# A hybrid diffusion step with expert retrieval: the dot products' second operand in PSUM, mixer products in two shared banks

**Trace summary.** One profiled execution on the slowest core, in us unless ns is written; L12 is line 12 of the kernel. 1 busy time (PEld: TensorE's weight loads), 2 busy tenths in 40 slices (PEclk: granted clock), 3 DMA queues, 4 the chain that ended last, 5 costly groups with the idle time before them and its releaser, 6 DMA issues.

```text
span 2739.7 us, 24107 instructions
## 1 busy us (share of the span) xinstructions
PE 2194.1 (80%) x7331; PEld 1137.6 (42%) x7331; DVE 1556.0 (57%) x3943; ACT 655.4 (24%) x1655; POOL 1724.1 (63%) x1585
## 2 busy tenths in 40 slices
PE   5875999977778887688886799998778877677776
PEld 3653655543433442243442365555343433222222
DVE  0026556675566777544555665667566688544444
ACT  1222225322112112122321222532212112111111
POOL 3005565656566766777777566666657777777775
PEclk9768999999999999999999899999999999999999
DMA  9847998989899999999999799899989999999997
GB/s 313 261 153 262 375 391 301 337 299 386 291 394 395 393 378 397 350 399 401 375 384 377 292 389 388 306 323 327 334 299 355 351 364 342 366 352 405 407 407 308
DMA packets 359635, 954.02 MB, mean 348 GB/s; under 512 B 29248, under 2 KB 159572, under 8 KB 359380
## 3 DMA queue, kind: packets, MB, share of 16 engines
q0 software_dynamic: 222976, 810.02, 78.5%
q1 hardware_dynamic: 99348, 98.60, 10.8%
q10 hardware_dynamic: 37184, 43.86, 4.8%
HBM read 950.00 MB, written 2.36 MB: 348 GB/s over the span
## 4 chain that ended last, share of the span: by engine, by line
PE 38%; DMA 22%; POOL 19%; DVE 11%; issue 8%; ACT 2%; ACTq 0%; SPq 0%; DVEq 0%; POOLq 0%
PE ps L1361 19%; DMA v_rows<-in_peer_v_dram,idx 11%; DMA u_rows<-in_peer_u_dram,idx 10%; POOL v_rows L467 10%; POOL u_rows L460 9%; PE ps L1131 5%; DVE u_rows L1027 5%; PE ps L1180 3%; PE ps L1312 2%; PE ps L1175 1%; PE ps L1110 1%; PE ps L1258 1%; PE ps L1284 1%; DMA ring<-in_w_ada_dram 1%; DMA ring<-in_w_in_dram 1%
## 5 line engine op out<-in xcount | busy, mean ns | idle before, releaser
L1361 PE MATMUL ps<-v_rows,diag 128*128 128x512 f32 x3072 | 1521.9, 629 | 425.6 <-DMA v_rows<-in_peer_v_dram,idx 237.6
L1027 DVE CUSTOM_DVE_ANT_0 u_rows<-u_rows,h 128x1024 f32<-128x1024 f32 x768 | 940.8, 1227 | 929.1 <-DMA u_rows<-in_peer_u_dram,idx 922.1
L460 POOL DMA_INDIRECT u_rows<-in_peer_u_dram,idx x768 | 879.5, 1145 | 449.7 <-issue 228.5
L467 POOL DMA_INDIRECT v_rows<-in_peer_v_dram,idx x768 | 821.1, 1069 | 519.5 <-PE ps L1361 353.2
L1361 PEld LDWEIGHTS ps<-v_rows,diag 128*128 128x128 f32 x3072 | 566.7, 198 | 1210.0 <-issue 929.8
L749 ACT ACTIVATE diag<-ident,weight 128x128 f32<-128x128 f32 x768 | 245.3, 390 | 534.3 <-DVE weight L1035 532.1
L743 ACT ACTIVATE gelu<-dots 128x4 f32<-128x4 f32 x192 | 39.4, 205 | 927.7 <-DVE dots L1027 924.9
L1131 PE MATMUL ps<-hT,q_tile 128*128 128x128 f32 (+1 forms) x1024 | 181.0, 330 | 0.0
L1131 PEld LDWEIGHTS ps<-hT,q_tile 128*128 128x128 f32 x1024 | 161.2, 194 | 35.9 <-issue 23.3
L1180 PE MATMUL ps<-ring,hT 128*128 128x256 f32 x480 | 116.6, 399 | 7.5 <-DMA ring<-in_w_in_dram 4.3
L1180 PEld LDWEIGHTS ps<-ring,hT 128*128 128x128 f32 x480 | 96.5, 202 | 35.8 <-issue 17.2
(11 more groups left out here) (176 smaller groups left out, 1394.3 us busy)
## 6 DMA issues: line engine op xcount, KB each, us to landing
ring<-in_w_ada_dram SPq DMA_DIRECT2D x48, 1024.0 KB, 14.8
q_tile<-in_peer_wq_dram ACTq DMA_DIRECT2D x32, 1024.0 KB, 13.1
ring<-in_w_in_dram SPq DMA_DIRECT2D x28, 1024.0 KB, 14.8
ring<-in_w_out_dram SPq DMA_DIRECT2D x16, 1024.0 KB, 12.7
u_rows<-in_peer_u_dram,idx POOLq DMA_INDIRECT x768, 6.7
v_rows<-in_peer_v_dram,idx POOLq DMA_INDIRECT x768, 6.6
ln_g<-in_ln_g_dram ACTq DMA_DIRECT2D x6, 512.0 KB, 8.1
ln_b<-in_ln_b_dram ACTq DMA_DIRECT2D x6, 512.0 KB, 10.7
```

The costliest lines, as they stand in the source:

```text
L460: nc.gpsimd.indirect_dma_start(u_rows[:, n % SLOTS, :], None, table_u, bass.IndirectOffsetOnAxis(idx[:, turn % NB, k:k + 1], 0)).then_inc( ...
L467: nc.gpsimd.indirect_dma_start(v_rows[:, n % SLOTS, :], None, table_v, bass.IndirectOffsetOnAxis(idx[:, turn % NB, k:k + 1], 0)).then_inc( ...
L1027: V.tensor_tensor_reduce(out=u_rows[:, n % SLOTS, :], in0=u_rows[:, n % SLOTS, :], in1=h2[:, turn % NB, :], scale=1.0, scalar=0.0, op0=ALU ...
L1361: ins_ = M.matmul(ps_y[:, half * 512:(half + 1) * 512], diag[:, n % DIAGS, :], v_rows[:, n % SLOTS, half * 512:(half + 1) * 512], start=(n ...
```

**Timings so far.**

| what | before |
|---|---|
| median of 3 runs | 2731.96 us |
| the profiled execution: its time, its span | 2741.54 us, 2739.7 us |
| PE, DVE, ACT, POOL busy | 2194.1, 1556.0, 655.4, 1724.1 us |
| dots L1027 on VectorE | x768, 940.8 us busy, mean 1227 ns |
| u gathers L460 on GpSimd | x768, 879.5 us busy, mean 1145 ns |
| v gathers L467 on GpSimd | x768, 821.1 us busy, mean 1069 ns |
| L467 idle before | 519.5 us, of it 353.2 us waiting for PE L1361 |
| transposes of a 128x128 tile L1079 on TensorE | x96, mean 327 ns |
| DMA | 954.02 MB, 348 GB/s over the span |
| chain that ended last | PE 38%, DMA 22%, POOL 19%, DVE 11%, issue 8% |

**Computes.**

```python
aq, ak, av, fx, nq, nk, nv, px = split(modulate(x, sh1, sc1) @ w_in)
mix = concat([a_out, fourier_mix(fx), n_out, multiscale_pool(px)]) @ w_out
x   = post_norm(ALPHA * x + g1 * mix)
h2  = modulate(x, sh2, sc2)
idx, g = top16_of_product_keys(h2 @ wq, k1, k2)          # 8 heads x 16 picks for every token
a   = einsum('td,tkd->tk', h2, u[idx])                   # 128 dot products of 1024 for every token
ff  = einsum('tk,tkd->td', g * gelu(a), v[idx])
x   = post_norm(ALPHA * x + g2 * ff)
```

**Patch.** Once in each turn, after its second pick, TensorE transposes the block's eight 128x128 tiles of `hT` into banks 4 and 5 (`ps_h`), and the dots from the turn's pick 12 on read that in place of `h2`. The first 12 dots of a turn still read `h2`. The input projections move to banks 2 and 3, beside the transposes and scores. The sides move to the first half of bank 7, one at a time, each after the copy of the one before; they are issued during the input projections rather than during attention, and for that the pooling columns are projected before those of neighbourhood attention. Waits for the shared banks are added.

```diff
-T_AQ, T_AKV, T_FX, T_NQ, T_NK, T_NV, T_PX = range(7)
+T_AQ, T_AKV, T_FX, T_PX, T_NQ, T_NK, T_NV = range(7)
+IN_COLS = [0, 1, 2, 6, 3, 4, 5]
+FILL, FILLED = 1, 12
...
-        self.att = self.gate + 4 + 2 * self.nb
-        self.att_len = max(self.pitch * len(self.jobs) + 6, 2 * SIDES)
+        self.side = max(self.proj + self.pitch * self.unit(T_PX, 0) + 3, self.gate - 15)
+        self.att = max(self.gate + 4 + 2 * self.nb, self.side + 2 * SIDES - 3)
+        self.att_len = self.pitch * len(self.jobs) + 6
...
-    return sum(PLANS[i].units + SIDES for i in range(s))
+    return sum(PLANS[i].units for i in range(s))
...
-        ps_proj = [ps[:, 4 + i, :] for i in range(2)]
+        ps_proj = ps_sc
+        ps_h = ps[:, 4:6, :].rearrange("p a n -> p (a n)")
+        ps_side = ps[:, 7, 0:2 * P]
...
-                sp.dma_start(ring[:, n % RING], w_view[kind][l][:, :, j * WT:(j + 1) * WT]).then_inc(w_landed[n % RING], 16)
+                c = IN_COLS[j] if kind == "in" else j
+                sp.dma_start(ring[:, n % RING], w_view[kind][l][:, :, c * WT:(c + 1) * WT]).then_inc(w_landed[n % RING], 16)
...
@@ ScalarE: the copies out of the side products @@
-                def side(n):
-
-                    st.take(proj_ready)
-                    src = ps_proj[st.taken["proj_ready"] % 2 ^ 1][:, 0:w]
...
-                    st.step(nc.scalar.activation(dst, src, ACT.Copy, scale=scale), proj_free)
-                    act.sem_inc(side_ready, 1)
...
-                    if k % 2 and k // 2 < SIDES:
-                        side(k // 2)
...
+            def sides(s):
+
+                T_ = PLANS[s]
+                w = T_.width
+                for n in range(SIDES):
+                    yield T_.side + 2 * n + 1
+                    st.take(side_done)
+                    src = ps_side[:, 0:w]
...
+                    st.step(nc.scalar.activation(dst, src, ACT.Copy, scale=scale), side_ready)
...
@@ VectorE: dot(n) @@
-                V.tensor_tensor_reduce(out=u_rows[:, n % SLOTS, :], in0=u_rows[:, n % SLOTS, :], in1=h2[:, turn % NB, :], scale=1.0,
+                if n % PICKS == FILLED:
+                    dve.wait_ge(h_ready, turn + 1)
+                rows = h2[:, turn % NB, :] if n % PICKS < FILLED else ps_h
+                V.tensor_tensor_reduce(out=u_rows[:, n % SLOTS, :], in0=u_rows[:, n % SLOTS, :], in1=rows, scale=1.0,
...
@@ TensorE @@
-                            pe.wait_ge(proj_free, st.given["proj_ready"])
+                            pe.wait_ge(turn_free, st.given["turn_ready"])
...
-                    if i == 0:
-                        pe.wait_ge(mo_free, outs_before(s)) if s else None
+                    if i == 0 and s > 0:
+                        pe.wait_ge(mo_free, outs_before(s))
+                        pe.wait_ge(row_copied, (l + 1) * ADA_T if l else ADA_T)
...
-                        if u == 0 and l > 0:
-                            pe.wait_ge(row_copied, (l + 1) * ADA_T)
+                        if u == 0:
+                            pe.wait_ge(turn_free, st.given["turn_ready"])
...
+                pe.wait_ge(proj_free, st.given["proj_ready"])
...
-                def side(n):
-                    if n == 0:
-                        pe.wait_ge(tables_in[c], 16 * (4 if c else 3))
-                    if n in (6, 8, 10):
-                        pe.wait_ge(side_ready, SIDES * s + {6: 4, 8: 6, 10: 8}[n])
-                    out = proj()
-                    if n < 4:
...
-                    st.give(ins_, proj_ready)
...
+                    if n == 0:
+                        pe.wait_ge(side_ready, SIDES * (s + 1))
...
-                    if k % 2 == 0 and k // 2 < SIDES:
-                        side(k // 2)
...
+            def sides(s):
+                T_ = PLANS[s]
+                l, c, w = T_.l, T_.c, T_.width
+                ins_before = sum(PLANS[i].units for i in range(s))
...
+                def side(n):
+                    if n == 0:
+                        pe.wait_ge(tables_in[c], 16 * (4 if c else 3))
+                        pe.wait_ge(in_ready, ins_before + T_.unit(T_PX, 0))
+                        pe.wait_ge(col_copied, len(PARTS) * l)
+                        pe.wait_ge(o_free, st.given.get("o_ready", 0) // 2)
+                    if n == 4:
+                        pe.wait_ge(in_ready, ins_before + T_.unit(T_NQ, 0))
+                    if n > 0:
+                        pe.wait_ge(side_ready, SIDES * s + n)
+                    out = ps_side
...
+
+                for n in range(SIDES):
+                    yield T_.side + 2 * n
+                    side(n)
+
+            def fills():
+
+                for turn in range(TURNS):
+                    b = turn % NB
+                    yield turn * PICKS + FILL
+                    pe.wait_ge(u_free, turn * PICKS)
+                    for k in range(KC):
+                        ins_ = M.transpose(ps_h[:, k * P:(k + 1) * P], hT[:, k, b * P:(b + 1) * P], ident[:])
+                    ins_.then_inc(h_ready, 1)
```

More of the change, by code:

```diff
@@ L340, in program @@
         att_in_ready = sem("att_in_ready")
+        side_done = sem("side_done")
         side_ready = sem("side_ready")
+        h_ready = sem("h_ready")
         s_ready = sem("s_ready")
@@ L641, in mixer @@
                     act.sem_inc(att_in_ready, 1)
-                def side(n):
-                    st.take(proj_ready)
-                    src = ps_proj[st.taken["proj_ready"] % 2 ^ 1][:, 0:w]
-                    scale = 1.0
-                    if n < 4:
[L649 to L657, removed]
-                    st.step(nc.scalar.activation(dst, src, ACT.Copy, scale=scale), proj_free)
-                    act.sem_inc(side_ready, 1)
                 def exponent(n):
@@ L710, in mixer @@
                 weights_exp(bs[0], 0)
+            def sides(s):
[5 more added lines that the diff above has]
+                    src = ps_side[:, 0:w]
+                    scale = 1.0
+                    if n < 4:
+                        dst = side_at(s, "dT", n)
+                    elif n < 6:
+                        dst = poolT[:, n - 4, 0:w]
+                    elif n < 8:
+                        dst = yT[:, n - 6, 0:w]
+                    elif n < 10:
+                        dst, scale = mixT[:, 6 + n - 8, T_.lo:T_.hi], p_scale[:, n - 8:n - 7]
+                    else:
+                        dst = mixT[:, 2 + n - 10, T_.lo:T_.hi]
+                    st.step(nc.scalar.activation(dst, src, ACT.Copy, scale=scale), side_ready)
             def late(s):
@@ L750, in weigh @@
                                          scale=weight[:, g % 2, m:m + 1]).then_inc(diag_ready, 1)
-            beside = Beside(modulation(0), modulation(1), *[mixer(s) for s in range(4)], *[late(s) for s in range(4)],
-                            *[roots(s) for s in range(4)], roots_y(), second(1), second(3), norms(), results())
+            beside = Beside(modulation(0), modulation(1), *[mixer(s) for s in range(4)], *[sides(s) for s in range(4)],
+                            *[late(s) for s in range(4)], *[roots(s) for s in range(4)], roots_y(), second(1), second(3), norms(), results())
             beside.until(-1 - WEIGHT_AHEAD)
@@ L1340, in mixer, with positions @@
                 key_scores(s, 0)
+            def sides(s):
+                T_ = PLANS[s]
+                l, c, w = T_.l, T_.c, T_.width
+                ins_before = sum(PLANS[i].units for i in range(s))
+                def positions(out, lo, src, by):
+                    if c == 0:
+                        return M.matmul(out[lo:lo + src(0).shape[1], 0:P], src(0), by[0], start=True, stop=True)
+                    for k in range(2):
+                        ins_ = M.matmul(out[lo:lo + src(k).shape[1], 0:2 * P], src(k), by[1][:, k, :], start=(k == 0), stop=(k == 1))
+                    return ins_
+                def side(n):
[9 more added lines that the diff above has]
+                    out = ps_side
+                    if n < 4:
+                        cc = slice(n // 2 * P, (n // 2 + 1) * P)
+                        ins_ = positions(out, 0, lambda k: side_at(s, "fx", k)[:, cc], (dftP[:, n % 2, :], dftL[:, n % 2]))
+                    elif n < 6:
+                        for g in (2 * (n - 4), 2 * (n - 4) + 1):
+                            cc = slice(g * HD, (g + 1) * HD)
+                            ins_ = positions(out, 64 * (g % 2), lambda k: side_at(s, "px", k)[:, cc], (poolP[:, g, :], poolL[:, g]))
+                    elif n < 8:
+                        for m in range(2):
+                            ins_ = M.matmul(out[:, 0:w], dftC[:, m, :], side_at(s, "dT", 2 * (n - 6) + m), start=(m == 0), stop=(m == 1))
+                    elif n < 10:
+                        for lo in (0, 64):
+                            ins_ = M.matmul(out[lo:lo + 64, 0:w], wp[lo:lo + 64, n - 8, :], poolT[lo:lo + 64, n - 8, 0:w], start=True, stop=True)
+                    else:
+                        for k in range(2):
```

(8 more changed lines are left out.)

**Predicted.** The loop over the picks was taken as bound in turn by GpSimd's gathers, full DMA engines and TensorE. Gains of 38 + 35 = 73 us less 10 us of cost gave 2732 - 63 = 2669 us, range 2600 to 2735.

**Effect.** Faster: a run takes 1.0% less time than it did.

| | median | ratio to before |
|---|---|---|
| before | 2727.78 us (2717.2 to 2733.38, 4 runs) | |
| after | 2697.01 us (2691.06 to 2705.89, 4 runs) | 0.9899, interval 0.9861 to 0.9937 |

The change made the kernel 1.0% faster, by about 28 to 31 us, where 63 us were forecast.

A forecast was written before the change was run, and what follows sets the result against it.

The forecast's parts named there:

- 256 us of holding up: In the loop over the picks, u and v gathers averaged 1145 and 1069 ns against 0.94 us, 256 us over 768 picks.
- the 155 us: Share of the gathers' holding up put on VectorE's dots, 941 of its 1556 us busy; should go once they read PSUM.
- What full DMA engines leave: Half of the 2520 us of picks, weights flowing at 396 GB/s against 408 at most: 3% gain, 38 us.
- What stretches bound by GpSimd gain: A fifth of the 2520 us of picks, at 378 GB/s, can gain 7%: 35 us.
- Where TensorE is full: Stretches where the mixer fills TensorE, 50.00 us busy of 50: nothing is gained.
- 10 us for the transposes and the sides' waits: 48 added transposes at 327 ns, 16 us of TensorE partly hidden, plus the sides' waits: 10 us off the gain.
- The danger named: Among the projections, 48 sides at 1.5 us delay v matmuls, no relief as DMA is full: 2774 us; slower, chance 0.09.

**Why the prediction was half right.**

The forecast was 2669 us, 63 us faster, with 2600 to 2735 as its range; the kernel went from 2727.8 to 2697.0 us, ratio 0.9899 (0.9861 to 0.9937), faster by 28 to 31 us. The direction and the mechanism held, the size was twice too large.

**Main cause of the outcome.** A VectorE dot that reads two SBUF operands stops a GpSimd gather that starts during it, until the dot's end; with one operand in PSUM it doesn't. With the dots alone put back on SBUF the kernel took 2735.9 us, 1.0051 of its before (1.0013 to 1.009), against 0.9899 with them on PSUM. So the operand is worth 41 us, though it took 214 us off GpSimd's busy time (1711 to 1498). A good part of the difference was kept back by the bytes: with every gather cut to half its bytes the same exchange was worth 137 us (2683.1 to 2546.0), 93 us without the last 96 of the 768 picks, where the cut had itself made new stalls. Of the 41 us the shared banks and the new order of the sides took back 14, which leaves 27, near the 28 to 31 measured. What keeps back the rest, over half of the relief even at half the bytes, stays open; a kernel with more gather buffers wasn't run.

**How much is held up.** The forecast reckoned 256 us of holding up from the gathers' means and gave the dots 155 us, their 60% of VectorE's busy time. Too low: 226 us went from before to after. Sharing by busy time was the wrong key. A gather is held up when a dot runs at its start; in the trace of before, 654 gathers did so, with a mean of 1309 ns where an undisturbed one takes 940, and that is 241 of the 256 us. The rest of VectorE's work held up next to nothing. The 155 us entered no term of the sum, so this error didn't move the forecast.

**What full DMA engines leave.** This is the step that failed: the forecast put half of the 2520 us of picks, those with weights flowing, at 3% for the distance from 396 to 408 GB/s, which is 38 us. In the longest such stretch, picks 128 to 320, in which weights of the second layer stream in beside the gathers, the kernel took 643 us before and 645 us after, 379 GB/s at a DMA share of 1.00 both times: nothing came of it, and with the operand alone exchanged it was 3 us (648 to 645). The term of 38 us is as large as the whole miss of 32 to 35 us. 408 GB/s had been read in a stretch with gathers alone, and nothing in the rows said that a mixture of gathers and weights could reach it: cut into pieces of 50 us, this stretch reached at most 400 GB/s before and 401 after. With half the bytes these picks did gain, 30 us of 603. A gather landed in 6.6 to 7.5 us at full rows and in 3.7 to 3.9 us at half.

**What stretches bound by GpSimd gain.** Forecast 7% on a fifth of the loop, 35 us. Measured from before to after 12 us of 194 (picks 320 to 384) and 14 us of 390 (picks 544 to 672), 26 us: right in kind, at 6% and 4%. With the operand alone exchanged the two gave 7 and 11 us, so a part of the 26 may be the difference between single traces.

**Where TensorE is full.** Forecast nothing in the stretches that the mixers share (picks 0 to 128 and 384 to 544); 8 us came there, and 14 us with the operand alone exchanged. These two stretches are 1033 us long and are not filled by TensorE from end to end: it was busy for 908 us of them. Halving the adds didn't make the relief worth more, 38 us, though at a granted clock of only 0.75 to 0.77.

**The cost of the rest.** Forecast 10 us for the transposes and the sides' waits. The 48 transposes added 6 us to TensorE's busy time, 273 ns each. The banks and the new order alone, without the transposes, cost 14 us (4 to 24 by the interval). The danger named, 48 sides at 1.5 us on TensorE's path, 72 us, didn't come. In which waits the 14 us lie stays open.

Added up from the traces of before and after, the picks took 33 us less: 26 in the stretches bound by GpSimd, 8 where the mixers run and nothing in the rest, with the cost of transposes and banks inside these numbers.

On the mechanism the Trainium skill, page "SBUF — State Buffer", section "SBUF: two separate sides", describes the pair of ports that VectorE and GpSimd share as an "exclusive lock", and not a split of bandwidth. By it a VectorE instruction with two SBUF inputs takes the lock too, but only against a GpSimd instruction that reads SBUF; that a DMA issued by GpSimd starves for descriptors it says only of VectorE's 2-port perf modes. The trace agrees that two SBUF inputs hold GpSimd up: 1309 ns for a gather that begins during a dot on SBUF, 938 ns on PSUM. What was held up here is the making of a gather's descriptors, beyond what the page says; the gather takes its row numbers from SBUF, and whether this read is what waits no run shows. The page also says that whoever starts first blocks the other fully, and here only one way shows: a gather that began 0 to 0.6 us ahead of a dot took 0.94 us and the dot kept its 1.23 us.

**What to carry to other kernels.**

A stall's length says what can be taken away, not what comes back. Before a price is put on it, ask in each stretch which limit stands right behind the one that is lifted, and take that limit's ceiling from a stretch with the same mixture of work, not from the fastest one of the trace. The cheapest test is to halve the suspected limit in both variants and see whether the difference between them grows.

Where GpSimd issues gathers beside VectorE, look at gathers that start during a VectorE instruction with two SBUF operands; if one operand can lie in PSUM and is read often, the stall goes at no cost to VectorE (1221 ns a dot against 1227). It was worth more where the DMA engines had room, 98 us against 35 outside the last picks.

**What the hardware showed that I had not expected.**

- Fewer bytes made a stretch slower. With the dots on SBUF, picks 672 to 736 went at 3.00 us a pick with half rows and at 2.57 us with full ones (before), because rows landed earlier and each dot then lay over the start of a v gather (1.45 us in place of 0.94). With the dots on PSUM and half rows they went at 2.50 us, which is two gathers of 0.95 us and two gaps of 0.30.
- A gather is held up only if it starts during the dot. In the trace of before it ended 0.81 to 0.82 us after the dot's end nearly always (a few at up to 1.05), whether it had begun 0.15 or 0.9 us into the dot, and no dot with such a gather took over 1.23 us.
- Less work on TensorE lowered its granted clock. With the adds halved the mean fell from 0.94 and 0.96 to 0.75 and 0.77, and an add matmul rose from 0.63 to 0.84 us, so that over half of the expected saving in TensorE's busy time was lost, 310 us in place of 750.
- The same program ran one stretch of 45 us ahead of the first pick at a granted clock of 0.70 in one run and 0.99 in another, which moved the first v gather by 12 us. Half a per cent of difference between two single traces isn't evidence here.
